# Delta rule: the updates of the chunk inverses transposed by VectorE in squares of 32, in place of TensorE products

**Trace summary.** One profiled execution on the slowest core, in us unless ns is written; L12 is line 12 of the kernel. 1 busy time (PEld: TensorE's weight loads), 2 busy tenths in 40 slices (PEclk: granted clock), 3 DMA queues, 4 the chain that ended last, 5 costly groups with the idle time before them and its releaser, 6 DMA issues.

```text
span 2965.2 us, 40573 instructions
## 1 busy us (share of the span) xinstructions
PE 2728.0 (92%) x16483; PEld 1771.4 (60%) x16483; DVE 1329.7 (45%) x2725; ACT 676.4 (23%) x1537; POOL 246.7 (8%) x369
## 2 busy tenths in 40 slices
PE   6999889989879898968999999999999999999998
PEld 3545788554333333424465558888854665688887
DVE  3644455452111111153855557764348455533443
ACT  2134222121101011112222433320022224333000
POOL 0000000001111111111201011100012010100000
PEclk9999999989989999988999999999999999999999
DMA  6104443166999999852111026532121110122320
GB/s 235 57 29 143 172 173 116 72 229 249 407 404 397 404 411 385 325 235 98 58 44 71 29 85 222 218 143 93 57 95 58 58 57 29 57 89 93 124 85 29
DMA packets 146814, 469.88 MB, mean 158 GB/s; under 512 B 15389, under 2 KB 28731, under 8 KB 120519
## 3 DMA queue, kind: packets, MB, share of 16 engines
q1 hardware_dynamic: 126468, 416.19, 36.9%
q0 software_dynamic: 18912, 50.36, 4.6%
q10 hardware_dynamic: 1251, 0.77, 0.1%
HBM read 460.90 MB, written 26.28 MB: 164 GB/s over the span
## 4 chain that ended last, share of the span: by engine, by line
PE 47%; DVE 5%; ACT 1%; issue 1%; POOL 0%; DVEq 0%; ACTq 0%; POOLq 0%
PE ps_l L2655 40%; PE ps_l L3177 2%; PE ps_l L76 1%; PE ps_l L3385 1%; DVE pT_notsel_l L3154 1%; DVE small_l L3152 1%; DVE small_l L3503 1%; PE ps_l L3843 0%; DVE pT_notsel_l L3144 0%; PE ps_l L3213 0%; PE ps_l L3259 0%; PE ps_l L159 0%; PE ps_l L3123 0%; PE ps_l L2839 0%; PE ps_l L3484 0%
## 5 line engine op out<-in xcount | busy, mean ns | idle before, releaser
L2148 PE MATMUL ps_m<-w_m,gatheredT_m 128*64 128x512 f32 (+1 forms) x816 | 307.6, 641 | 48.8 <-issue 45.9
L2655 PE MATMUL ps_l<-ring_l,hT_l 128*128 128x256 f32 (+3 forms) x960 | 313.2, 469 | 0.0
L2655 PE MATMUL ps_l<-early,hT_l 128*128 128x512 f32 (+1 forms) x576 | 260.9, 592 | 6.9 <-ACT arena_l L3839 3.3
L2655 PEld LDWEIGHTS ps_l<-ring_l,hT_l 128*128 128x128 f32 x960 | 174.6, 190 | 104.0 <-issue 83.2
L2148 PEld LDWEIGHTS ps_m<-w_m,gatheredT_m 128*64 128x64 f32 (+1 forms) x816 | 107.4, 164 | 184.2 <-issue 181.2
L2266 DVE TENSOR_TENSOR silu_m<-silu_m,ps_m 128x256 f32<-128x256 f32 x42 | 17.7, 421 | 364.1 <-ACT silu_m L2218 363.9
L2655 PE MATMUL ps_l<-hT_l,ring_l 128*128 128x256 f32 (+1 forms) x704 | 179.3, 404 | 0.9 <-ACT arena_l L3734 0.9
L369 PE MATMUL ps_a<-arena_a,ring_a 128*128 128x512 f32 (+2 forms) x496 | 169.6, 518 | 0.9 <-DVE arena_a L516 0.9
L2655 PE MATMUL ps_l<-ring_l,arena_l 128*128 128x256 f32 x768 | 169.1, 379 | 0.7 <-ACT arena_l L168 0.7
L2655 PEld LDWEIGHTS ps_l<-early,hT_l 128*128 128x128 f32 x576 | 105.1, 194 | 107.3 <-issue 96.9
L2655 PEld LDWEIGHTS ps_l<-ring_l,arena_l 128*128 128x128 f32 x768 | 145.8, 190 | 21.3 <-ACT arena_l L168 1.6
(11 more groups left out here) (623 smaller groups left out, 4276.0 us busy)
## 6 DMA issues: line engine op xcount, KB each, us to landing
w_m<-in_exp_w_gate SPq DMA_DIRECT2D x51, 1024.0 KB, 13.3
w_m<-in_exp_w_up SPq DMA_DIRECT2D x51, 1024.0 KB, 16.5
w_m<-in_exp_w_down SPq DMA_DIRECT2D x51, 1024.0 KB, 12.0
ring_l<-in_mlp_w SPq DMA_DIRECT2D x22, 2048.0 KB, 8.2
ring_a<-in_mod_w SPq DMA_DIRECT2D x12, 2048.0 KB, 9.0
pT_notsel_l<-in_mod_w POOLq DMA_DIRECT2D x24, 1024.0 KB, 5.8
early<-in_mlp_w SPq DMA_DIRECT2D x10, 2048.0 KB, 8.3
ring_a<-in_w_mod SPq DMA_DIRECT2D x9, 2048.0 KB, 8.9
```

The costliest lines, as they stand in the source:

```text
L2148: mm = pe_.matmul(PS[h * rows:(h + 1) * rows, 2, :], hg[s % 2][:, k, h * rows:(h + 1) * rows], gu_w[w][:, k, :, :], start=k == 0, stop=k = ...
L2655: mm = pe_.matmul(out, lhsT, rhs, start=start, stop=stop, **group)
```

**Timings so far.**

| what | value |
|---|---|
| median of 3 runs | 2972.88 us (2962.91 to 2974.17) |
| profiled execution, its own time | 2966.99 us |
| profiled execution, span | 2965.2 us |
| PE busy | 2728.0 us (92%), 16483 matmuls |
| DVE busy | 1329.7 us (45%), 2725 instructions |
| ACT busy | 676.4 us (23%), 1537 instructions |
| mean granted TensorE clock | 0.968 of full speed |

**Task.**

```python
CHUNK = 64
    lmat = jnp.where(tri_strict, jnp.einsum('nbhik,nbhjk->nbhij', kb, kc) * decay, 0.0)
    eye = jnp.eye(CHUNK, dtype=lmat.dtype)
    tinv = lax.linalg.triangular_solve(eye + lmat, jnp.broadcast_to(eye, lmat.shape),
                                       left_side=True, lower=True, unit_diagonal=True)
    u = jnp.einsum('nbhij,nbhjv->nbhiv', tinv, vc * bc[..., None])
    w = jnp.einsum('nbhij,nbhjk->nbhik', tinv, kb * jnp.exp(gc)[..., None])
...
o_f, s_f = gated_delta_chunked(q, k, v, g[:, :, 0], beta[:, :, 0], s0_fwd)
o_b, s_b = gated_delta_chunked(fl(q), fl(k), fl(v), fl(g[:, :, 1]), fl(beta[:, :, 1]), s0_bwd)
```

**Patch.**

`turn_pe` and `turned_act` go, and with them the second half of `second_pe`. VectorE subtracts only the update of `mt_of` (256 columns in place of 512) and then writes `m_of` as `mt_of` transposed in squares of 32 by 32; so it also makes the first `m_of`. Up to level 4 the inverses are zero outside the 32 by 32 squares on the diagonal, and after level 5 `m_of` isn't read, so that squares of 32 are enough.

```diff
-        def turn_pe(s):
-            pe_.wait_ge(mt_r.sem, s + 1)
-            if with_out(s):
-                pe_.wait_ge(r_exp.sem, 2 * (s - NCT + 1))
-            else:
-                pe_.wait_ge(w_ev.sem, s)
-            for h in range(4):
-                for d in range(2):
-                    for c in range(2):
-                        mm = pe_.matmul(PS[rows(c), UB, sq64(d, h)], mt_of(s, d)[rows(c), sq64(0, h)], ident[rows(c), rows(c)], start=True, stop=True)
-            mm.then_inc(tn_mm.sem, tn_mm.up())
...
         def first_pe(s, l, d):
             if l == 1:
                 pe_.wait_ge(lt_r.sem, s + 1)
-                pe_.wait_ge(m_ev.sem, s + 1)
+                pe_.wait_ge(m_ev.sem, 2 * s + d + 1)
...
         def second_pe(s, l, d):
             pe_.wait_ge(t1_ev[d].sem, (INV - 1) * s + l)
+            if l == 1 and d == 0:
+                if with_out(s):
+                    pe_.wait_ge(r_exp.sem, 2 * (s - NCT + 1))
+                else:
+                    pe_.wait_ge(w_ev.sem, s)
...
-            if l < INV - 1:
-                for h in range(4):
-                    for c in range(2):
-                        t = t1[rows(c), sq64(d, h)]
-                        mt = mt_of(s, d)[rows(c), sq64(0, h)]
-                        mm = pe_.matmul(PS[rows(c), UB + d, sq64(1, h)], mt, t, start=True, stop=True)
...
-                    turn_pe(s + 1)
...
-        def turned_act(s):
-            act_.wait_ge(tn_mm.sem, s + 1)
-            act_.activation(mm2[s % 2].rearrange("p (d w) -> p d w", d=2)[:, :, 256:512], PS[:, UB, :].rearrange("p (d w) -> p d w", d=2),
-                            ACT.Copy).then_inc(m_ev.sem, m_ev.up())
...
         def setup_dve(s):
...
             dve_.tensor_tensor(mt, eye, mt, ALU.subtract).then_inc(mt_r.sem, mt_r.up())
+            dve_.wait_ge(mt_r.sem, s + 1)
+            for d in range(2):
+                dve_.transpose(m_of(s, d), mt_of(s, d)).then_inc(m_ev.sem, m_ev.up())
...
         def second_dve(s, l, d):
             dve_.wait_ge(up_mm[d].sem, (INV - 1) * s + l)
...
-            n = 512 if l < INV - 1 else 256
-            w = mm2[s % 2][:, d * 512:d * 512 + n]
-            dve_.tensor_tensor(w, w, PS[:, UB + d, 0:n], ALU.subtract).then_inc(up_ev[d].sem, up_ev[d].up())
+            dve_.wait_ge(m_ev.sem if l == 1 else up_ev[d].sem, 2 * s + d + 1 if l == 1 else up_ev[d].n)
+            mt = mt_of(s, d)
+            signal = up_ev[d] if l == INV - 1 else up_sub
+            dve_.tensor_tensor(mt, mt, PS[:, UB + d, 0:256], ALU.subtract).then_inc(signal.sem, signal.up())
+            if l < INV - 1:
+                dve_.wait_ge(up_sub.sem, up_sub.n)
+                dve_.transpose(m_of(s, d), mt).then_inc(up_ev[d].sem, up_ev[d].up())
```

More of the change, by code:

```diff
@@ L853, in mixers @@
         dt, vnew = SQ[:, 0:512], [SQ[:, 512:1024], arena(512)]
-        r_mm, g_mm, q_mm, rf_mm, tn_mm, wk_mm, vn_mm, ds_mm, o_mm = (sig(n) for n in
-            ("r_mm", "g_mm", "q_mm", "rf_mm", "tn_mm", "wk_mm", "vn_mm", "ds_mm", "o_mm"))
+        r_mm, g_mm, q_mm, rf_mm, up_sub, wk_mm, vn_mm, ds_mm, o_mm = (sig(n) for n in
+            ("r_mm", "g_mm", "q_mm", "rf_mm", "up_sub", "wk_mm", "vn_mm", "ds_mm", "o_mm"))
         r_relu, dt_r, r_exp, kg_r, kd_r, m_ev, w_ev, vn_ev = (sig(n) for n in
@@ L1130, in delta_act @@
                     value_act(s, 0)
[L1131 to L1135, removed]
+                if s < 0:
+                    cf_square_act()
+                if not new:
                     for k in range(4, KD):
```

**Forecast.** TensorE's in-order stream was taken to set the pace where the change acts. Levels 7, turn 8 and issue time 1 us sum to 16 us off 2972.9, so 2957 us, range 2943 to 2973.

**After the run.** The kernel now needs 1.3% less time.

The changed kernel takes 2934.21 us (median of 4 runs, 2929.37 to 2939.04); the kernel before took 2973.53 us in the same comparison (2962.91 to 2980.38). The ratio is 0.9871, with a 95% interval of 0.9837 to 0.9905.

What follows compares the result with a forecast made beforehand.

Steps and rivals of the forecast that it cites:

- the levels: Inverse levels, 4 in each of 6 tiles: each falls from 5.33 to 5.04 us, 7 us off in all.
- the turn: First inverse of each tile, made by identity products and a ScalarE copy: two transposes replace its 1.89 us, 8 us off.
- issue time: TensorE: the 960 matmul records removed, with their weight loads, take a little issue time with them, 1 us.
- 4.20 + 2X: Length of a level in us from second set to second set, X being one VectorE transpose; break-even at X = 0.565.
- The strongest way to the other side: Levels: float32 transpose takes 0.85 us, 24 levels lose 14 us, VectorE becomes the pace, 2987 us; slower had chance 0.09.

**Why the prediction was too cautious: near on the schedule, wrong on what fewer instructions are worth.**

The measured gain is 39 us (2973.5 to 2934.2 us, ratio 0.9871, interval 0.9837 to 0.9905), where 16 us were forecast as the sum of 7 us for the levels, 8 us for the turn and 1 us for issue time. In the profiled pair the delta rule's stretch is 30.8 us shorter: 19.6 us by the shorter schedule, where 15 us were forecast, and 11.2 us because fewer TensorE instructions are fetched while large loads run, where 1 us was forecast.

**What bounds the stretch.** The prediction said that TensorE's in-order stream sets the pace there. It does: with the 2 MB loads of the later modulation (a product that TensorE computes in between) cut to an eighth in both kernels, the stretch went from 255.69 to 236.13 us, while VectorE was busy 12 us more.

**The levels: 7 us forecast, about 9.6 us in the schedule.** The forecast put a level at 4.20 + 2X us with a transpose X of 0.42 us, so 5.04 us. The transpose takes 0.445 us, by which the formula gives 5.09 us; the level takes 4.94 us. VectorE's recorded operations overlap, which was not counted: a subtraction starts 0.37 us after the transpose ahead of it, though that is recorded as 0.45 us long. So the last first set starts sooner. A level gains 5.33 - 4.94 = 0.39 to 0.40 us, times 24.

The Trainium skill ("VectorE: DVE Perf Modes", The three transpose paths) says that VectorE transposes only in separate 32 by 32 blocks, with 311 ns for a 128 by 128 bfloat16 tile. No run here transposes bfloat16; the trace has 445 ns for 128 by 256 float32, and the change only needs such blocks.

**The turn: 8 us forecast, about 10 us in the schedule.** In a steady tile of the kernel before, the stretch from the first product of a tile to level 1's second sets takes 503.79 - 488.10 = 15.69 us, and from there to the next modulation 5.60 us. With only the turn put back it took 15.70 and 5.19 us, and in the changed kernel 13.80 and 5.78 us. The turn is therefore worth 1.3 us a steady tile, as forecast, and VectorE does take back the rest of its 1.9 us. Tiles 0 and 1, where TensorE's granted clock is at half for 10.2 us each before and 6.8 us after (small loads), give about 2.5 us each. With the turn kept the whole kernel took 2946.2 us, 12 us more than the changed one.

**Issue time: 1 us forecast. This is the step that failed.** The prediction said that the 960 matmul records removed, with their weight loads, should take "a little issue time with them: 1 us". They were worth 11.2 us in the profiled pair, and this is the main cause of the miss. In the kernel before, TensorE stopped 11 times in the middle of a run of like products, 15.1 us in all; after the change 3 times, 2.8 us. Two runs show that this comes from TensorE's instructions and the loads together. With 768 of the removed records put back as products that nobody reads, placed where TensorE waits anyway, a level without a stop stayed at 4.94 us, but the stops came back (10, 17.5 us) and the kernel took 2957.8 us, 23.6 us more. With the same products and the loads of the later modulation cut to an eighth, the stretch took 237.15 us, 1.0 us more than without the products. The kernel before lost 20.3 us of its stretch to those loads: 15.0 us as idle time of TensorE, which is its stops, and 5.3 us as longer busy time, with its granted clock at half (1.2 GHz) for 27.2 us against 20.4 us with the small loads. The changed kernel lost 9.0 us, 6.5 us of it idle. Of that only 2.8 us are stops; 3.6 us are products of the later modulation that now come before their load has landed, a cost that the shorter schedule brings with it and that the prediction didn't count. The distance between the two kernels was 30.8 us with full loads and 19.6 us with small ones.

What a kernel loses to the loads follows how fast it uses up instructions. With small loads TensorE's stretch has 47 records (matmuls and weight loads) per us with the products put back, 45 before and 41 after; the loads cost 29.9, 20.3 and 9.0 us.

**How a stop comes about.** The instruction queue moved this in the stretch of the kernel before, of the changed kernel and of the one with the products put back (packets, MB, share of the DMA engines):

```profile
q8 instruction: 46, 0.75, 1.1%
```

```profile
q8 instruction: 38, 0.62, 1.1%
```

```profile
q8 instruction: 44, 0.72, 1.1%
```

The kernel before has 5777 matmuls and 5776 weight loads there, 251 for each of the 46 packets of 16.3 KB, so the queue carries TensorE's program. Three readings of the traces tie the stops to it:

- The stops of the kernel before lie 254, 255, 1521, 1522, 1776 or 2030 records apart, which is 1, 6, 7 or 8 times 253 to 255 records. TensorE stops at the end of a block.
- All 27 stops of the four kernels with full loads end 2.3 to 2.7 us after the start of a packet, though they begin anywhere from 0.1 to 2.1 us after it. TensorE goes on when the next block is there.
- The packet itself takes about as long beside a load (1.1 us, and 1.0 us with small loads), but it starts later. Counted in TensorE's records, the eleven packets that end the stops of the kernel before start 147 to 220 records later than the same packets of the same kernel with small loads; the other packets start at most 144 records later, most of them less than 60. With the small loads there is no stop.

So a block that is fetched late stops TensorE. The Trainium skill ("Runtime: NRT & Kernel Launch", Instruction fetch mechanics) says that an engine's sequencer fetches its instructions by a DMA queue of its own, in 16 KiB blocks of 256 instructions. The trace agrees on the size of a block. The section also says that the fetch is hidden behind the issue of instructions; here, with large loads in flight and instructions this short, it isn't, and the measurement decides. Why the packet starts late, as by a queue behind the load's own packets, is not shown: the trace doesn't say when TensorE asks for a block.

**What stays open.** The medians are 39 us apart, the profiled executions 28 us, with an interval of the ratio that allows 28 to 48 us. So about 8 us of the 39 us stand in no difference that the profiles show. Each kernel has one profiled execution, and how far the stops vary from execution to execution wasn't measured; the times of the kernel with the products put back (2951 to 2960 us) and of the changed one (2929 to 2939 us) do not overlap. Of the 5.3 and 2.6 us by which TensorE is busy longer beside full loads, the clock's part wasn't separated.

The strongest way to the other side, a transpose at 0.85 us, did not come true (0.445 us).

**What to carry to other kernels.**

Small products in an unrolled kernel cost instructions as well as time on the engine. Where large loads run beside dense TensorE code, as here, look in the timeline for stops in the middle of runs of like products, put down to "issue", and count them before pricing a change that adds or removes hundreds of matmuls; removing instructions can then be worth more than the schedule says, and filling an engine's idle time with products isn't free. To price it, cut the loads and compare the same stretch. Then look at the products that read those loads: once the code around them is shorter, they may be the ones that wait.

Trading TensorE products for a VectorE transpose pays where TensorE sets the pace and the waits for VectorE that it adds are shorter than what TensorE drops. Here TensorE dropped 0.93 us a level and got 0.39 us; added waits took the other 0.54 us. Work out the later of the two directions, as it is the one that releases TensorE.

**What the runs showed of the hardware that was not expected.**

- The same 768 matmul records with their weight loads, in TensorE's waiting time, cost 1.0 us with light DMA traffic (47 GB/s in the stretch) and 21.8 us beside the 2 MB loads.
- VectorE's records of dependent or neighbouring operations on SBUF overlap: the 0.45 us transpose is followed after 0.37 us by the next subtraction, and two transposes in a row are 0.77 us together.
- Cutting 20 loads from 2 MB to 256 KB, with every instruction and wait kept, made the stretch of the kernel before 20.3 us shorter, though no product of the modulation waited for its load there.
- Instruction packets took about as long beside the 2 MB loads as without them (1.1 and 1.0 us), but started up to 220 TensorE records later, and each stop ended 2.3 to 2.7 us after a packet's start.
- A wait of TensorE for a load can stand as "issue" in the profile: two of 1.11 and 1.66 us ended 0.09 us after the load's landing.
